# Reordering weight splits, a gate load and one vector step at the group boundaries of a projection

### What does this kernel compute?

```python
h = rmsnorm(x, norm1_g)
proj = h @ w_in                     # 2304 tokens x 1024, 1024 x 3600
bch, qkv, z, ab = ...               # b, c, h: 512 columns each; q, k, v, z: 512; ab: 16
y = b_gate * depthwise_conv_centred(c_gate * h, conv_w)   # then a group norm
qkv = silu(depthwise_conv_centred(qkv, conv_w))           # q and k: l2norm per head
```

### What was edited?

Three orders are changed. SP issues the load of the gate columns right after the store of z's last chunk, ahead of the stores of k (chunk 4), v and q of the last chunk; it still waits there for q's last product. POOL splits the next group's h between q's and k's last squares, where the last group splits its gate columns; b and q follow k's last squares as before, and the counts for which the splits wait are renumbered. DVE runs `gate_b` of chunk 5 ahead of `norm` of chunk 4; in the other chunks the order stays.

```diff
@@ SP
+                    if c == NC - 1 and not more:
+                        computed(sp, "q", NC - 1, g)
+                        sp.dma_start(whole[3][:, :, 0:16], dram["w_ab"]).then_inc(w_loaded[3], 16)
                     store(*behind(c), g)
                     store("v", c, g)
                     store("q", c, g)
                     if last:
                         load("q", g + 1, ("q", g))
-                if c == NC - 1 and not more:
-                    computed(sp, "q", NC - 1, g)
-                    sp.dma_start(whole[3][:, :, 0:16], dram["w_ab"]).then_inc(w_loaded[3], 16)
                 store("k", NC - 1, g)
@@ POOL
-                    if c == NC - 1 and not more:
-                        split_gates()
+                    if c == NC - 1:
+                        if more:
+                            split("h", g + 1, g * 7 + 9)
+                        else:
+                            split_gates()
                     squares_low("k", c, g)
                 if more:
-                    for i, j in enumerate("hbq"):
-                        split(j, g + 1, g * 7 + (i + 9))
+                    for i, j in enumerate("bq"):
+                        split(j, g + 1, g * 7 + (i + 10))
@@ DVE
                     conv("b", c, g)
+                    if c == NC - 1:
+                        gate_b(c, g)
                     if c:
                         norm("b", c - 1, g)
-                    gate_b(c, g)
+                    if c < NC - 1:
+                        gate_b(c, g)
```

### What does the profiler show before the change?

One profiled execution on the slowest core, in us unless ns is written; L12 is line 12 of the kernel. 1 busy time (PEld: TensorE's weight loads), 2 busy tenths in 40 slices (PEclk: granted clock), 3 DMA queues, 4 the chain that ended last, 5 costly groups with the idle time before them and its releaser, 6 DMA issues. The chain is left out here.

```text
span 2866.4 us, 44846 instructions
## 1 busy us (share of the span) xinstructions
PE 2599.8 (91%) x14945; PEld 2307.4 (80%) x14946; DVE 1841.1 (64%) x2201; ACT 1016.3 (35%) x2174; POOL 1277.3 (45%) x949
## 2 busy tenths in 40 slices
PE   4999999999985999999979994798999999999991
PEld 3999999999974999999968884676787888878870
DVE  6366565565643777777743335879867766687773
ACT  6154163361543334334332222222233333333223
POOL 3123212212214766766722220565656666666660
PEclk9999999999997999999989996899999999999995
DMA  4012111120113222222034445498677777787777
GB/s 168 13 61 64 42 43 57 48 65 33 55 37 100 66 76 67 67 75 67 23 128 147 146 146 191 132 354 276 216 227 245 234 234 234 253 296 234 233 264 278
DMA packets 223038, 408.14 MB, mean 142 GB/s; under 512 B 14408, under 2 KB 103736, under 8 KB 222904
## 3 DMA queue, kind: packets, MB, share of 16 engines
q1 hardware_dynamic: 207624, 350.91, 35.1%
q0 software_dynamic: 15296, 55.59, 8.2%
HBM read 326.01 MB, written 80.44 MB: 142 GB/s over the span
## 5 line engine op out<-in xcount | busy, mean ns | idle before, releaser
L508 PE MATMUL project_proj<-hT_high,project_w_high 128*128 128x412 f32 (+3 forms) x1392 | 475.3, 341 | 27.9 <-POOL project_w_low L465 18.2
L508 PE MATMUL project_proj<-hT_low,project_w_high 128*128 128x412 f32 (+3 forms) x1392 | 474.7, 341 | 0.0
L508 PE MATMUL project_proj<-hT_high,project_w_low 128*128 128x412 f32 (+3 forms) x1392 | 474.5, 341 | 0.0
L1907 PE MATMUL experts_h<-experts_w_high,experts_xT_high 128*128 x832 | 339.5, 408 | 20.9 <-DVE experts_w_low L1807 12.5
L1807 DVE TENSOR_TENSOR experts_w_low<-experts_w_whole,experts_w_high 128x2048 fp32r<-128x2048 f32 x128 | 335.0, 2617 | 4.4
L1907 PE MATMUL experts_h<-experts_w_low,experts_xT_high 128*128 x832 | 334.4, 402 | 0.0
L1907 PE MATMUL experts_h<-experts_w_high,experts_xT_low 128*128 x832 | 329.4, 396 | 0.0
L470 POOL TENSOR_TENSOR project_squares_low<-project_squares_whole,project_squares_high 128x410 fp32r<-128x410 f32 (+1 forms) x72 | 76.0, 1055 | 540.2 <-ACT project_squares_high L608 540.1
L508 PEld LDWEIGHTS project_proj<-hT_high,project_w_high 128*128 128x128 f32 (+1 forms) x1392 | 261.2, 188 | 35.0 <-POOL project_w_low L465 19.6
L1805 DVE CAST experts_w_high<-experts_w_whole 128x2048 fp32r<-128x2048 f32 x128 | 194.7, 1521 | 118.3 <-DMA experts_w_whole<-in_w_dram 118.0
L508 PEld LDWEIGHTS project_proj<-hT_high,project_w_low 128*128 128x128 f32 (+1 forms) x1392 | 261.1, 188 | 4.8 <-issue 0.7
(11 more groups left out here) (302 smaller groups left out, 5438.6 us busy)
## 6 DMA issues: line engine op xcount, KB each, us to landing
experts_w_whole<-in_w_dram SPq DMA_DIRECT2D x128, 1024.0 KB, 8.3
experts_w_whole<-in_w_dram SPq DMA_DIRECT2D x32, 2048.0 KB, 13.6
delta_qkv<-feat SPq DMA_DIRECT2D x36, 768.0 KB, 4.9
project_w_whole<-in_w_tiles_dram SPq DMA_DIRECT2D x28, 512.0 KB, 3.7
feat<-project_out SPq DMA_DIRECT2D x48, 205.0 KB, 2.0
x_rows<-output_x SPq DMA_DIRECT2D x19, 512.0 KB, 6.4
xn_rows<-output_xn SPq DMA_DIRECT2D x19, 512.0 KB, 6.5
normalise_x<-in_x_dram SPq DMA_DIRECT2D x18, 512.0 KB, 3.2
```

The lines of the kernel that those rows point to most:

```text
L508: r = pe.matmul(dst, w[s][:, kt, 0:m], x[:, kt, lo:hi], start=kt == 0 and i == 0, stop=kt == KD - 1 and i == 2)
L1907: m = pe.matmul(out[:, :], x[p][:, kt, :], w, start=kt == 0 and i == 0, stop=kt == KD - 1 and i == 2)
```

### What were the times without the change?

| | us |
|---|---|
| median of 3 runs (2863.74 to 2867.34) | 2864.3 |
| the profiled execution: its own time | 2868.18 |
| its span, first to last instruction | 2866.4 |
| PE busy in the span | 2599.8 (91%) |
| POOL busy | 1277.3 (45%) |
| DVE busy | 1841.1 (64%) |

### What did the forecast say?

TensorE was taken to bound the projection, so only its waits and low clock could be won: 14.7 + 11.5 + 5.0 = 31.2 us, less 2.1, 29.1. From the median 2864.3 that gives 2835, range 2830 to 2846.

### Faster or slower?

Faster: a run takes 0.85% less time than it did.

| | median us | runs | ratio to the kernel before, 95% interval |
|---|---|---|---|
| before, first series | 2865.82 | 4 | |
| changed | 2842.35 | 4 | 0.9915 [0.9897, 0.9932] |
| changed, second series (before 2865.81, 19 runs) | 2840.81 | 5 | 0.9916 [0.9902, 0.9929] |

The kernel became faster by 23.5 and 25.0 us; 29.1 was forecast, 2835 within 2830 to 2846. Both intervals leave out 1 by far. The profiled execution of the changed kernel took 2843.9 us (span 2842.2) and was the longest of the four.

A forecast was written before the change was run, and what follows sets the result against it.

The forecast's parts named there:

- h split earlier: At three group boundaries, POOL splits h before k's last squares: wait and low clock go, 4.9 us each, 14.7 in all.
- rival of the late h: At the boundaries h still lands late or the clock is not won back: 2839 to 2848 with large give-back, chance 0.11.
- The clock: TensorE's low clock after long waits: 1.7 us at each of three h waits, 1.9 at the gates, 7.0 in all.
- Gates: Gate columns loaded earlier: TensorE's whole wait of 9.4 + 0.2 us and 1.9 of clock go, 11.5.
- gate_b: At b's last chunk, run ahead of chunk 4's norm: all four waits at the sums go, 5.0 us.
- The give-back: New waits at the sums of b's first chunk in the next group: 0.7 us three times, 2.1 given back.
- bound of 1.1: New wait at the sums of b's first chunk if two taps are delayed: 1.1 us each, 3.3 for three.
- The last step, from the stage to the median: Stage gain passes to the end one for one; profiled 2868.2 gives 2839.1, the median 3.9 lower gives 2835.2.

The follow-up runs named there:

- h_load_late: Against the changed kernel: the load of the next h issued behind that of the next b; 2856.98 us, 0.9970 of the kernel before.
- gate_b_only: Kernel before with only DVE's gate of b's last chunk moved ahead of the norm of chunk 4; 2860.82 us, ratio 0.9982.
- gates_only: Kernel before with only the load of the gate columns issued earlier; 2854.72 us, ratio 0.9968.
- store_first: Changed kernel with the store of k's chunk 4 put ahead of the load of the next b; 2836.47 us, 0.9899 of the kernel before.
- before_2: The kernel before, nothing altered, in another profiled execution; projection 793.2 us, scan 571.9 us.
- before_3: The kernel before, nothing altered, in a further profiled execution; projection 796.9 us, scan 574.4 us.

### Why was the prediction right, point by point?

**h split earlier.** 14.7 forecast. The three waits of 3.23 us went in every execution. The split began at 258.33 and not at 257.5: the traffic of its load had all but ended at 257.0 (the DMA engines' share is 0.06 from there to 257.5), much as read from the earlier trace rows, but POOL, which waited for that load, started 1.3 us later. Quiet DMA engines were not yet a landed load. So h was ready 1.1 us ahead of TensorE (261.83 against 262.91), not 2.1. The rival of the late h was nearer than I had it; `h_load_late` is that rival made true.

**The clock.** 1.7 us per wait was read from one execution in which all three boundaries had the same. Over five executions with the wait (before three times, `gate_b_only`, `gates_only`) the 24 matmuls behind it take 4.59 to 7.32 us where 4.48 is undisturbed: 0.1 to 2.8 us, 1.6 on average over the 15 waits and 1.7 over the nine of the kernel before. The mean was about right; that the one profile at hand lay near it was luck.

**Gates.** 11.5 forecast. The wait (9.6) and the slower matmuls behind it (24 in 5.7 to 6.9 us in place of 4.2) went, 11.3 together; the split was ready at 813.25, 1.6 us ahead of TensorE's 814.86. Alone: 11.1 by the medians.

**gate_b.** 5.0 forecast, 5.0 by the medians when measured alone, 5.1 by the traces. The load of v lands late as foreseen, yet in time: split at 161.75 to 165.25, asked for at 166.52, so 1.3 us to spare where 1.1 was worked out.

**The give-back.** This term was mis-sized. I took 0.7 three times, with a bound of 1.1; it was 1.0 on average and 0.1 for the late start of the next matmul, 3.3 in all and not 2.1. The chain was the one described: k's reciprocal started 3.8 us earlier (3.7 worked out; 275.12 to 271.35), then POOL's split of q met two taps of b, which took 0.81 and 2.55 us in place of 0.43 and 0.65. That the bound of 1.1 came so close is not explained, since the prediction gives it without its working. The Trainium skill's rule on the port that DVE and GpSimd share (SBUF — State Buffer, "Who interferes with whom") spoke for that bound, and the trace agrees with the rule: the second tap ends at 279.21, 0.45 after the split's subtraction (278.76). With the bound the sum is 31.2 - 3.3 = 27.9 for the stage; 27.6 was measured. What the prediction did not see is why q's norm comes so late: the taps of v's last chunk wait for a store that SP holds back behind the load of b, as `store_first` showed.

**The last step, from the stage to the median,** is the one that was off: 2841 to 2842 was measured, 6 to 7 us above the 2835. Against the 2840.81 of the second series, 1.5 of 5.6 us lie in the starting point (the median of the kernel before is 2864.3 over three runs and 2865.8 over 19), 1.5 in the stage (29.1 against 27.6), and 2.6 between the stage and the median: of 27.6 us in the stage the medians show 25.0, with an interval of 20 to 28 that includes it. The forecast subtracted a loss read from one execution, itself 2.4 us above the median of 19 runs, from the median of three; nothing in those runs tells what share of the pauses' clock cost the median one had. The scan adds 1.6 us on average after the change, and the spans of the seven profiled executions, 2865.9 and 2840.0 on average, lie 25.9 apart, which is 27.6 less 1.6 to within 0.1. So what the stage wins passed to the end one for one but for the scan; whether the scan's 1.6 are chance is open.

**A loose reading.** The prediction puts DVE among the engines that are busy for half of the first group or less; by the earlier trace rows it is 102.39 of 192.2 us, 53%. Nothing hangs on it.

### What carries over to other kernels?

A pause of TensorE at a stage boundary is removed by the order of an engine that is mostly idle, provided the data are there: read the end of the transfer and the next start of the consuming engine, not the issue alone. When the bounding engine moves forward by some microseconds, look for the nearest work that does not move with it; here it was a store queued behind an unrelated load and a split on POOL, and moving either took away the three new waits. Count what is expected in the stage that changes, over several executions; the total time carries the accidents of all the others.

### What did the runs show of the hardware that was not expected?

The same pause costs very different amounts of clock. In two executions of the kernel before, PE came to h's matmuls at the same 457.56 us after the same wait, listed at 3.08, and finished them 2.7 us apart. before_2, then before_3:

```profile
457.56 0.46 PE L508 MATMUL project_proj<-hT_high,project_w_high 128*128 128x410 f32 x1 [3.08 <-POOL project_w_low L465]
...
462.15 0.35 PE L526 MATMUL project_nsum<-project_squares_high,ones 128*128 128x410 f32 x1
```
```profile
457.56 0.71 PE L508 MATMUL project_proj<-hT_high,project_w_high 128*128 128x410 f32 x1 [3.08 <-POOL project_w_low L465]
...
464.88 0.35 PE L526 MATMUL project_nsum<-project_squares_high,ones 128*128 128x410 f32 x1
```

The stretches that hold them: granted clock 1.00 from 457.0 to 462.5 in the first, 0.53 from 457.0 to 464.0 in the second, close to the lower level of 1.2 GHz.

```profile
457.00:462.50 5.50, 4.94 (x26) 4.78 (x26) 5.43 (x4) 0.55 (x1) 4.45 (x3) 1.00 0.13 41
```
```profile
457.00:464.00 7.00, 6.44 (x20) 6.27 (x21) 5.46 (x4) 0.55 (x1) 4.44 (x3) 0.53 0.16 55
```

The short pauses at the sums of b cost no clock at all: behind 35 of them, 0.5 to 1.6 us long, in nine executions, the next 24 matmuls of the projection take the undisturbed 4.48 to 4.52 us.

So a single profile prices one of the long pauses only to within some 1.5 us either way (0.1 to 2.8 around a mean of 1.6), and a change that removes several of them should be judged by the mean.
